# Merging the smallest query block of an attention group into an earlier step, on one Trainium2 core

**Profiler page.** How to read it: one execution, slowest core, us unless ns; L and a number is a source line. 1 busy time by engine, 2 the same in 40 slices (tenths; PEclk the granted TensorE clock), 3 DMA queues, 4 the chain that set the end, 5 groups by cost and what they waited for, 6 DMA issues and landing times.

```text
span 2812.3 us, 49103 instructions
## 1 busy us (share of the span) xinstructions
PE 2769.3 (98%) x18736; PEld 2673.9 (95%) x18736; DVE 1409.7 (50%) x3191; ACT 889.2 (32%) x1671; POOL 568.6 (20%) x371
## 2 busy tenths in 40 slices
PE   8999999999999999999999999999999999999997
PEld 8999989899999999999989999988999999999997
DVE  6766666657333333333576666665653333333335
ACT  5444444544011111111453344345522111111114
POOL 1111100452121212112320000005412121212124
PEclk9999999999999999999999999999999999999999
DMA  5411211442111111111241111123411111111113
GB/s 182 144 60 59 72 72 71 141 169 79 53 38 52 37 52 37 52 36 53 77 159 62 62 61 62 70 93 121 169 70 38 53 37 52 37 52 37 52 38 127
DMA packets 59159, 210.46 MB, mean 75 GB/s; under 512 B 7016, under 2 KB 16624, under 8 KB 55840
## 3 DMA queue, kind: packets, MB, share of 16 engines
q1 hardware_dynamic: 55648, 174.64, 17.9%
q0 software_dynamic: 3408, 34.42, 3.0%
HBM read 163.36 MB, written 51.97 MB: 77 GB/s over the span
## 4 chain that ended last, share of the span: by engine, by line
PE 92%; DVE 3%; issue 2%; ACT 1%; POOL 1%; DMA 0%; SPq 0%; DVEq 0%; ACTq 0%; POOLq 0%
PE ps L1527 77%; PE ps L1662 4%; PE ps L1684 4%; PE ps L1623 2%; PE ps L1680 1%; PE ps L1633 1%; PE ps L1635 1%; DVE XL L1100 1%; DVE ACC L1091 1%; PE ps L1514 1%; POOL RB L631 0%; PE ps L1507 0%; DVE WL L1134 0%; PE ps L1645 0%; ACT XH L764 0%
## 5 line engine op out<-in xcount | busy, mean ns | idle before, releaser
L1527 PE MATMUL ps<-XH,WH 128*128 128x384 f32 (+1 forms) x3096 | 1027.7, 332 | 18.0 <-DVE WL L1149 8.0
L1527 PE MATMUL ps<-XH,WL 128*128 128x384 f32 (+1 forms) x3096 | 1023.1, 330 | 0.0
L1527 PE MATMUL ps<-XL,WH 128*128 128x384 f32 (+1 forms) x3096 | 1018.8, 329 | 0.0
L1527 PE MATMUL ps<-U,WH 128*128 128x384 f32 (+1 forms) x3072 | 747.8, 327 | 0.0
L592 POOL TENSOR_TENSOR WL<-WS,WH 128x1024 fp32r<-128x1024 f32 x160 | 384.3, 2403 | 1741.7 <-ACT WH L735 1741.6
L1527 PEld LDWEIGHTS ps<-XH,WH 128*128 128x128 f32 x3096 | 583.9, 189 | 29.4 <-issue 26.5
L1527 PEld LDWEIGHTS ps<-XH,WL 128*128 128x128 f32 x3096 | 583.5, 188 | 11.5 <-issue 11.5
L1527 PEld LDWEIGHTS ps<-XL,WH 128*128 128x128 f32 x3096 | 584.2, 189 | 3.9 <-issue 3.9
L1527 PEld LDWEIGHTS ps<-U,WH 128*128 128x128 f32 x3072 | 540.7, 188 | 0.0
L1527 PE MATMUL ps<-U,WL 128*128 128x384 f32 (+1 forms) x1536 | 501.5, 326 | 0.0
L735 ACT CAST WH<-WS 128x1024 fp32r<-128x1024 f32 x208 | 216.8, 1045 | 645.6 <-PE ps L1527 640.3
(11 more groups left out here) (138 smaller groups left out, 2127.6 us busy)
## 6 DMA issues: line engine op xcount, KB each, us to landing
WS<-w_in SPq DMA_DIRECT2D x209, 512.0 KB, 4.4
k_out<-KT SPq DMA_DIRECT2D x16, 672.0 KB, 3.2
x_scr<-XRES POOLq DMA_DIRECT2D x6, 1536.0 KB, 5.4
v_out<-VT SPq DMA_DIRECT2D x16, 544.0 KB, 4.9
o_scr<-OT SPq DMA_DIRECT2D x14, 544.0 KB, 2.7
XRES<-x_scr POOLq DMA_DIRECT2D x4, 1536.0 KB, 7.7
BIAS<-nc_scr SPq DMA_DIRECT2D x8, 672.0 KB, 4.9
toep_scr<-rel_scr SPq DMA_DIRECT2D x1, 5120.0 KB, 23.0
```

The costliest lines, as they stand in the source:

```text
L1527: return pe.matmul(bank[:, 0:w], wt, xt, start=m == 0, stop=m == 3 * tiles - 1, skip_group_check=False)
```

**Old kernel.**

| | kernel before |
|---|---|
| runs, us | 2811.93, 2812.97, 2816.13 |
| span of the profiled execution, us | 2812.3 |
| the three B groups, us from the start | 310.8 to 510.4 |
| the seven C groups, us from the start | 1463.5 to 1894.7 |
| PE busy in the span, us | 2769.3 (98%) |
| DVE busy, us | 1409.7 (50%) |
| ACT busy, us | 889.2 (32%) |
| granted TensorE clock, mean | 0.996 |

**Reference program.**

```
s = einsum('bqhd,bkhd->bhqk', q, k) * 64 ** -0.5 + (decay or learned bias)
p = softmax(where(visible, s, -1e30), axis=-1)
out = einsum('bhqk,bkhd->bqhd', p, v)
```

**Modification.** Block 0 leaves its own step. In groups of kinds B and C it becomes a third block of the step that holds blocks 3 and 2: block 3 has tile places 0 to 3, block 2 has places 4 to 6, block 0 gets place 7. `SLOTS` becomes a table by kind (kind A keeps the one before), the groups have six steps and eight rounds instead of seven and nine, and `SLOT_END` for B and C is redrawn: the round s = 4 now has 40 products in B (48 in C), and two dense steps, 4 and 5, end in it. Since blocks 2 and 0 share a bank, DVE and ACT wait for both before they read either (`bank_until`). The row statistics get six columns for each parity of s instead of four. The outputs of kinds B and C take 128 columns each in PSUM bank 6 instead of 256. The casts and splits that stood at s = 6 and s = 7 now stand at the last step and the round after it; on ACT the query cast is written ahead of the weight cast of the same round.

```diff
--- before.py
+++ after.py
@@ -31,14 +31,17 @@
 C_BAND = 640
 SAMPLE = 8
 
-SLOTS = [[7], [6], [5], [4], [3, 2], [1, SAMPLE], [0]]
+SLOTS = {"A": [[7], [6], [5], [4], [3, 2], [1, SAMPLE], [0]],
+         "B": [[7], [6], [5], [4], [3, 2, 0], [1, SAMPLE]],
+         "C": [[7], [6], [5], [4], [3, 2, 0], [1, SAMPLE]]}
+TILE_AT = [0, 4, 7]
 
 SLOTS_LAST = [[2], [1], [0], [5], [4], [3], [7], [6], [SAMPLE]]
 
 
 SLOT_END = {"A": [28, 56, 82, 106, 132, 156, 174, 194, 216],
-            "B": [28, 56, 82, 106, 132, 156, 174, 194, 216],
-            "C": [26, 50, 74, 98, 122, 146, 170, 194, 216],
+            "B": [28, 56, 82, 106, 146, 172, 194, 216],
+            "C": [26, 50, 74, 98, 146, 170, 194, 216],
             "last": [0, 14, 30, 46, 63, 85, 107, 129, 150, 171, 192]}
 VALUES_AT = 4
 
@@ -101,7 +104,7 @@
         self.att, self.g0, self.proj = att, g0, proj
         self.f, self.last, self.nxt = f, last, nxt
         self.base, self.unit, self.loaded = {}, 0, 0
-        self.pace, self.slots = (att, SLOTS) if proj else ("last", SLOTS_LAST)
+        self.pace, self.slots = (att, SLOTS[att]) if proj else ("last", SLOTS_LAST)
         self.order = [b for slot in self.slots for b in slot]
 
     def until(self, s):
@@ -115,6 +118,23 @@
     def spot(self, k):
 
         return next((s, k - self.until(s)) for s in range(len(self.slots)) if k in self.blocks(s))
+
+    def tile(self, k):
+
+        return TILE_AT[self.spot(k)[1]]
+
+    def bank_until(self, k):
+
+        return max(k1 for k1 in self.blocks(self.spot(k)[0]) if k1 == k or self.tile(k1) // 4 == self.tile(k) // 4)
+
+    def column(self, k):
+
+        return P * self.spot(k)[1] * (2 if self.att == "A" else 1)
+
+    def score(self, k, m=0):
+
+        s, j = self.spot(k)
+        return 6 * (s % 2) + 2 * j + m
 
     def at(self, i, name, k=0):
 
...
@@ -931,15 +954,15 @@
                             for k in sec.blocks(s - 1):
                                 empty_turned(k)
                             if sec.proj:
+                                if s == len(sec.slots) - 1:
+
+                                    act.wait_ge(sem["S"], sec.at(i, "S", 18))
+                                    act.wait_ge(sem["evD"], sec.at(i, "evD", 3))
+                                    act.copy(Qh[:, 0:TOK], QT[:, :]).then_inc(sem["qkhi"], 1)
                                 if s in (4, 5):
                                     u = s - 4
                                     hi_unit(sec, i, u, u, 1, sec.at(i, "D", 3 * u + 3))
-                                if s == 6:
-
-                                    act.wait_ge(sem["S"], sec.at(i, "S", 18))
-                                    act.wait_ge(sem["evD"], sec.at(i, "evD", 3))
-                                    act.copy(Qh[:, 0:TOK], QT[:, :]).then_inc(sem["qkhi"], 1)
-                                if s == 7:
+                                if s == len(sec.slots):
                                     act.wait_ge(sem["evD"], sec.at(i, "evD", 6))
                                     act.wait_ge(sem["kc"], sec.at(i, "kc", 16))
                                     act.copy(Kh[:, :], KT[:, :]).then_inc(sem["qkhi"], 1)
@@ -1273,23 +1296,23 @@
                         def scores(k, m):
 
                             _, _, n, b0 = block_of(kind, sec.order[k])
-                            s, j = sec.spot(k)
-                            q, bank = 4 * (s % 2) + 2 * j + m, 2 + 2 * m + j
+                            s, o = sec.spot(k)[0], P * sec.tile(k)
+                            q, bank, at = sec.score(k, m), 2 + 2 * m + o // 512, o % 512
                             dve.wait_ge(sem["ttr"], sec.at(i, "ttr", 2 * k + m))
-                            dve.wait_ge(sem["S"], sec.at(i, "S", 2 * k + m + 1))
+                            dve.wait_ge(sem["S"], sec.at(i, "S", 2 * sec.bank_until(k) + m + 1))
                             dve.memset(hold[:, :], 0.0)
                             nb = banks_of(n)
                             dve.tensor_tensor_reduce(
-                                out=PR[:, s % 2, m, 512 * j:512 * j + n].rearrange("p (b w) -> p b w", b=nb), in0=ps[:, bank:bank + nb, 0:n // nb],
+                                out=PR[:, s % 2, m, o:o + n].rearrange("p (b w) -> p b w", b=nb), in0=ps[:, bank:bank + nb, at:at + n // nb],
                                 in1=BIAS[:, 0 if kind == "A" else m, b0:b0 + n].rearrange("p (b w) -> p b w", b=nb), scale=1.0, scalar=3.0e38,
                                 op0=ALU.add, op1=ALU.min, accum_out=NM[:, q:q + 1]).then_inc(sem["ttr"], 1)
 
                         def empty_turned(k):
-                            dve.wait_ge(sem["T"], sec.at(i, "T", k + 2))
+                            dve.wait_ge(sem["T"], sec.at(i, "T", sec.bank_until(k) + 2))
                             if k == 0:
 
                                 dve.wait_ge(sem["fst"], 32)
-                            for dst, src in turned(kind, sec.order[k], sec.spot(k)[1], 1):
+                            for dst, src in turned(kind, sec.order[k], sec.tile(k), 1):
                                 ins = dve.tensor_copy(dst, src)
                             ins.then_inc(sem["tD"], 1)
 
@@ -1297,7 +1320,7 @@
                             s, j = sec.spot(k)
 
                             dve.wait_ge(sem["pv"], sec.at(i, "pv", sec.until(s + 1)))
-                            q, o, e = 4 * (s % 2) + 2 * j, 2 * P * j, 2 * (s % 2) + j
+                            q, o, e = sec.score(k), sec.column(k), 2 * (s % 2) + j
                             if kind != "A":
                                 if k == 0:
                                     dve.wait_ge(sem["ost"], sec.at(i, "ost"))
@@ -1318,8 +1341,8 @@
                         def sums(k):
 
                             (s, j), n = sec.spot(k), block_of(kind, sec.order[k])[2]
-                            q, e = 4 * (s % 2) + 2 * j, 2 * (s % 2) + j
-                            weights = [PR[:, s % 2, m, 512 * j:512 * j + n] for m in range(2)]
+                            q, e, o = sec.score(k), 2 * (s % 2) + j, P * sec.tile(k)
+                            weights = [PR[:, s % 2, m, o:o + n] for m in range(2)]
                             dve.wait_ge(sem["ex"], sec.at(i, "ex", 2 * k + 2))
                             dve.reciprocal(RI[:, q:q + 2], L[:, q:q + 2]).then_inc(sem["ri"], 1)
                             dve.wait_ge(sem["ri"], sec.at(i, "ri", k + 1))
@@ -1410,10 +1433,10 @@
                                     low_keys(sec.at(i, "qkhi", 4))
                                 for k in sec.blocks(s - 2):
                                     normed(k)
-                            if sec.proj and s == 6:
+                            if sec.proj and s == len(sec.slots) - 1:
                                 low_unit(0)
                                 low_queries(sec.at(i, "qkhi", 3))
-                            if sec.proj and s == 7:
+                            if sec.proj and s == len(sec.slots):
                                 low_unit(1)
                                 if kind != "A":
                                     low_keys(sec.at(i, "qkhi", 4))
@@ -1611,13 +1634,13 @@
 
                         def block_scores(k):
                             q0, k0, n, _ = block_of(kind, sec.order[k])
-                            j = sec.spot(k)[1]
+                            bank, at = 2 + sec.tile(k) // 4, sec.tile(k) % 4 * P
                             if sec.order[k] == SAMPLE:
                                 pe.wait_ge(sem["pad"], 2 * (sec.layer + 1))
                             half = [slice(0, 64), slice(64, P)]
                             w = n // banks_of(n)
                             for b, o in enumerate(range(0, n, w)):
-                                out = [ps[:, 2 + 2 * m + j + b, :] for m in range(2)]
+                                out = [ps[:, bank + 2 * m + b, at:512] for m in range(2)]
                                 q, keys = slice(q0, q0 + P), slice(k0 + o, k0 + o + w)
                                 for m in range(2):
                                     pe.matmul(out[m][:, 0:w], Qh[half[m], q], Kh[half[m], keys], start=True, stop=False)
@@ -1652,20 +1675,19 @@
                             else:
                                 emptied(1 + sec.until(s))
                             for k in sec.blocks(s):
-                                j = sec.spot(k)[1]
+                                a = sec.tile(k)
                                 if kind == "A":
                                     pe.wait_ge(sem["comb"], sec.at(i, "comb", k + 1))
                                 else:
                                     pe.wait_ge(sem["sc"], sec.at(i, "sc", 2 * k + 2))
                                 for m in range(1 if kind == "A" else 2):
                                     for n, (o, v, _) in enumerate(key_tiles(kind, sec.order[k])):
-                                        ins = pe.transpose(both(m)[0:v, (4 * j + n) * P:(4 * j + n + 1) * P],
```

(31 more changed lines are left out.)

**Predicted.** PE's own stream was taken to bound each B and C group. A wait of 13.4 us less a saving of 3.7 gave 9.7 us longer, span 2822.0, median 2822.7 us; 8-in-10 range 2816.5 to 2827.5.

**After the run.**

| | before | after |
|---|---|---|
| median of the runs, us | 2813.64 (5 runs) | 2825.08 (5 runs) |
| span of the profiled execution, us | 2812.3 | 2823.3 |
| that execution's own run, us | | 2825.08 |
| mean granted clock | 0.996 | 0.994 |

What follows compares the result with a forecast made beforehand.

Steps and rivals of the forecast that it cites:

- The wait: Round 4, product 144 waits for DVE to empty dense step 4: 1.76 us lost per B group, 1.16 per C, 13.4 in all.
- The race from the transposes: Round 4: PE reaches product 144 after 2.45 us (B) or 3.04 (C), DVE's list takes 4.00 or 3.99.
- The saving: PE's switches between dense products and attention pieces: 0.37 us less a group, 3.7 us in ten; at most 1.24 a group.
- The term of the scores: Block 0's first score pair behind block 2 takes some 0.06 us instead of 0.26: 0.20 us saved a group.
- the outputs: Outputs of three blocks, 32 matmuls behind products, take 2.05 us, as 28 plus four did before: nothing saved.
- one restart of 0.17: Dense products on PE: one restart behind outputs goes, 0.17 us saved a group.
- What was to cost nothing: DVE's extra scores, shared bank, casts and splits, bias loads and POOL's order: covered by slack, no added time.
- Rivals 2, 3 and 4: DVE in time, 2809.3 us (0.08); larger saving, 2814.0 us (0.07); later wait at outputs, 2827.7 us (0.05).
- Rival 1: Clock falls at the new wait: 1.7 us more per B group, 2827.8 us; all ten, 17 us more; chance 0.10.
- the signs of being wrong: No PE idle time in round 4, clock under 1.00, or another wait at outputs or the next group's first scores.
- the likeliest case: A wait of 1 to 2 us in round 4, little saved: chance 0.70, range 2818.5 to 2826 us.
- A sign that was too blunt: Saving is right if PE's stream without the idle time is 0.3 to 0.5 us shorter a group.

Runs made afterwards that it cites:

- the early emptying: The change, with DVE emptying dense step 4 ahead of the copy of the turned weights in round 4 (B, C): 2805.27 us, 0.9972 of the kernel before.
- without the merge: The kernel before, dense steps 4 and 5 both ending in round 4 and PE's transposes there put 13/20 into its products: 2828.31 us, ratio 1.0049.
- the late turn: The change, with PE's transposes of round 4 put 15/20 instead of 11/20 into the round's products: 2851.35 us, 1.0132 of the kernel before.

**Why the prediction was right, and where its sizes were off.**

The forecast was 9.7 us longer; measured from group to group it is 14.2 (wait) - 6.0 (saving) + 3.0 (slow clock) = 11.2 us.

- **The wait: right in place, cause and size.** The race from the transposes was given as 4.14 us for DVE with the restart in both kinds (4.00 or 3.99 and 0.14), and it took 4.14 us in both. The loss was given as 1.76 and 1.16 us a group; against the early emptying it is 1.83 and, as a mean of the seven, 1.24 us, 14.2 us in ten groups instead of 13.4. What was missing is some 0.08 us a group, 0.03 of it in the spacing of the second product behind the wait (0.10 us wider, where 0.07 was taken); the rest is not assigned.
- **The saving: too small.** 0.37 us a group was forecast and 0.58 to 0.61 us measured, 6.0 us instead of 3.7. The term of the scores held: 0.28 us behind block 2 where 0.48 stood alone. The step that failed is the outputs: 32 matmuls behind products were priced at 2.05 us by a surcharge of 0.15 us read from 20, and take 1.90 us. At 0.055 us each, 20 in 1.24, 28 in 1.68, four in 0.37 and now 32 in 1.90 us all leave 0.14 to 0.15 us for a visit, behind scores or behind products, so one visit less saves 0.15 us. Only the 20 of block 1 and `SAMPLE` take 0.15 us more, in the chain after as before (1.39 us), so the surcharge goes with those blocks and not with the place; why was not tested. The products save 0.26 us in the chain of a C group (products 98 to 215 take 20.29 us before, in rounds 4 to 8, and 20.03 us with the early emptying, in rounds 4 to 7), where one restart of 0.17 was counted: two stretches of products go, since before there were nine of them and now there are seven. The three together, 0.20 + 0.15 + 0.26, are the 0.61 us of the C group.
- **What was to cost nothing cost nothing.** No other new wait shows at the outputs of the three blocks, at the transposes, or at the next group's scores; the early emptying leaves PE busy through whole groups. Rivals 2, 3 and 4 are out: the DVE list was late, the saving did not reach 1.24 us, and there is no second wait.
- **Rival 1 came in part.** A clock under 1.00 in these windows was among the signs of being wrong, and two of the ten windows show it, so the likeliest case did not hold whole. Rival 1 had a chance of 0.10 and the price of 1.7 us a group; in the profiled execution it took two B groups of three, at 69.28 - (66.08 - 64.25 + 65.95) = 1.50 us each. The 1 us windows behind the wait that ended at 355.68, and 5 us behind the second and the third B group's:

```profile
356.00:357.00 1.00, 1.00 (x14) 0.68 (x12) 0.02 (x1) 0.00 (x0) 0.00 (x0) 1.00 0.00 0
...
358.00:359.00 1.00, 1.00 (x14) 1.00 (x12) 0.69 (x6) 0.88 (x5) 0.00 (x0) 0.50 0.00 0
425.00:430.00 5.00, 5.00 (x42) 4.06 (x43) 2.56 (x15) 2.51 (x8) 0.00 (x0) 0.66 0.00 0
495.00:500.00 5.00, 5.00 (x53) 4.49 (x54) 2.18 (x13) 2.52 (x8) 0.00 (x0) 1.00 0.12 48
```

The clock is still at 2.4 GHz while PE goes on (1.00 from 356 to 357 us, during the next scores) and at 1.2 GHz from 358 us (0.50), during outputs, which then take 2.3 instead of 1.24 us. The Trainium skill (TensorE: Matmul & The Clock Gate, "A second HAM failure mode: psum-queue depth-cycling") tells of a kernel in which frequent short idle times between groups of matmuls make the clock go down and up. The traces agree in that a short wait can bring a slow stretch, here with one wait in a group of 60 to 70 us: behind some waits of 1.55 us and behind all ten of 2.4 to 2.7 us. Behind the 34 waits of 0.3 to 1.12 us in the changed groups of these kernels there is none.
- **The sum.** The too small saving (2.3 us) makes up for part of the too small wait (0.8 us) and of the clock (3.0 us) that the likeliest case left out; 1.5 us remain. That the total came this close is in part luck. Besides, 0.7 us were taken for what lies around the span, from the median of three runs and the span of one execution that need not be the same; in every run whose own span is listed it is 1.7 to 1.9 us (2825.08 - 2823.3 = 1.8 in the profiled execution after the change).
- **A sign that was too blunt.** The saving was to count as right if PE's stream without the idle time became 0.3 to 0.5 us shorter. In the change it does (61.34 to 61.00 us in C, 64.84 to 64.53 in the third B group), although the saving is 0.58 to 0.61: the idle time shown leaves out 0.28 us of what the wait costs, and that part stays in the stream.

The merge is worth having when the emptying is moved: the kernel with the early emptying is faster than both, by 0.28% (0.17 to 0.39%) than the kernel before. The groups account for 6.0 us of that, about 0.21%.

**What to carry to other kernels.**

When work is merged into fewer rounds, look for what every round did once, for here it was the emptying of one dense step as the last act of a round: the merged round has two, and the second one's buffer is needed before the round's list is through. Such a wait can be priced before it exists, as a race from the event that both sides share, with durations that the trace already has. An engine with much idle time overall can still be late, and the cure is its order: here the emptying belonged in the gap before the copy.

**What the runs showed of the hardware that was not expected.**

- A wait of PE that is repeated at the same place of like groups can meet the fall of the clock in some of them and not in others: with 1.55 us in two of three B groups of the change and in one of three without the merge; with 2.4 to 2.7 us in all ten of the late turn. A fall cost 1.4 to 1.6 us of time on top of the wait in twelve of thirteen cases and 2.85 us in the other.
- The idle time that the profile gives for a wait of PE is about 0.28 us less than what the wait costs (1.24 against 0.96, 1.83 against 1.55 us).
